# Sharing one pool between operands and activations, and keeping whole weight sets in DRAM, in a two-layer hybrid decoder trunk

**Profile.** How to read it: one execution, slowest core, us unless ns; L and a number is a source line. 1 busy time by engine, 2 the same in 40 slices (tenths; PEclk the granted TensorE clock), 3 DMA queues, 4 the chain that set the end, 5 groups by cost and what they waited for, 6 DMA issues and landing times.

```text
span 4812.6 us, 92156 instructions; the slowest of 8 cores (4754.4 to 4812.6 us)
## 1 busy us (share of the span) xinstructions
PE 4521.1 (94%) x27484; PEld 2174.6 (45%) x27484; DVE 3501.8 (73%) x7198; ACT 2359.9 (49%) x4597; POOL 977.9 (20%) x1547
## 2 busy tenths in 40 slices
PE   7879999999988999999979999999998999999999
PEld 3334445454444444444434545454444444444434
DVE  7667686867867767777657786767777867777676
ACT  3234556565534554355534555465645544556222
POOL 2112222221223122231122221121122231211000
PEclk9989999999999999999999999999999999999999
DMA  8988657654997558884586656544666887554655
GB/s 187 238 246 229 198 177 242 206 170 145 260 235 207 182 181 250 222 226 167 171 252 195 186 197 207 198 154 160 216 206 201 216 232 236 189 172 157 204 192 188
DMA packets 408758, 974.34 MB, mean 202 GB/s; under 512 B 46256, under 2 KB 46512, under 8 KB 408272
## 3 DMA queue, kind: packets, MB, share of 16 engines
q1 hardware_dynamic: 364592, 883.53, 55.2%
q0 software_dynamic: 43680, 84.92, 12.3%
HBM read 800.40 MB, written 252.76 MB: 219 GB/s over the span
## 4 chain that ended last, share of the span: by engine, by line
PE 78%; DMA 12%; issue 3%; DVE 3%; POOL 1%; ACT 1%; SPq 1%; DVEq 0%; ACTq 0%; POOLq 0%
PE ps L602 77%; DMA XP<-xd 2%; DMA GP<-xd 2%; DMA XM<-xd 1%; DMA xd<-XP 1%; DMA XP<-xT 1%; DMA W<-w2a 1%; DMA W<-w 1%; SPq L647 1%; DVE XP L620 1%; ACT ETP L611 1%; DVE XO L620 1%; DMA W<-s 0%; DVE MX L620 0%; DMA s<-W 0%
## 5 line engine op out<-in xcount | busy, mean ns | idle before, releaser
L602 PE MATMUL ps<-XO,W 128*128 128x512 f16 x9856 | 2317.3, 380 | 43.9 <-ACT ps L610 15.9
L602 PEld LDWEIGHTS ps<-XO,W 128*128 128x128 f16 x9856 | 925.2, 98 | 1074.8 <-issue 98.3
L602 PE MATMUL ps<-GP,W 128*128 128x512 f16 x4928 | 1193.0, 387 | 105.6 <-DVE XP L620 63.1
L611 ACT ACTIVATE ETP<-ps,RQK 128x512 bf16<-128x512 f32 (+1 forms) x1072 | 649.8, 638 | 237.0 <-PE ps L602 228.6
L620 DVE SCALAR_TENSOR_TENSOR XP<-ps,XP 128x512 f32<-128x512 f32 x768 | 519.0, 688 | 338.4 <-PE ps L602 264.6
L602 PEld LDWEIGHTS ps<-GP,W 128*128 128x128 f16 x4928 | 462.9, 99 | 638.4 <-issue 178.9
L611 ACT ACTIVATE FT<-ps 128x512 f16<-128x512 f32 x704 | 419.9, 596 | 596.6 <-PE ps L602 439.3
L602 PE MATMUL ps<-MX,WM 128*128 128x512 f16 x2944 | 695.4, 384 | 17.8 <-DVE MX L620 9.0
L620 DVE SCALAR_TENSOR_TENSOR FT<-FT,ps 128x512 f16<-128x512 f16 x704 | 481.7, 684 | 240.9 <-ACT FT L611 229.9
L618 DVE TENSOR_TENSOR W<-W 128x512 f16<-128x512 f16 (+2 forms) x1200 | 547.3, 465 | 93.0 <-DMA W<-s 38.1
L637 POOL TENSOR_SCALAR_AFFINE_SELECT ETP<-ETP 128x512 bf16<-128x512 bf16 x364 | 253.4, 699 | 1408.2 <-ACT ETP L611 1405.7
(11 more groups left out here) (159 smaller groups left out, 4014.5 us busy)
## 6 DMA issues: line engine op xcount, KB each, us to landing
W<-s SPq DMA_DIRECT2D x264, 640.0 KB, 5.1
XP<-xd SPq DMA_DIRECT2D x480, 256.0 KB, 6.8
xd<-XP SPq DMA_DIRECT2D x384, 256.0 KB, 6.4
XM<-xd SPq DMA_DIRECT2D x256, 256.0 KB, 5.8
s<-W SPq DMA_DIRECT2D x88, 640.0 KB, 7.9
WM<-swin SPq DMA_DIRECT2D x210, 256.0 KB, 5.0
W<-s SPq DMA_DIRECT2D x48, 960.0 KB, 6.7
W<-w POOLq DMA_DIRECT2D x176, 256.0 KB, 9.0
```

What stands on the lines that cost most here:

```text
L602: inst = e.matmul(out, lhsT=lhsT, rhs=rhs, start=st, stop=sp_, skip_group_check=True)
L611: return e.activation(func=func, **a)
```

**Old kernel.**

- time, median: 4813.41 us
- the profiled execution: its own time: 4813.68 us
- its span, slowest of eight cores: 4812.6 us (cores 4754.4 to 4812.6)
- mean granted TensorE clock, that core: 0.979
- TensorE matmul busy: 4521.1 us, 94%
- VectorE busy: 3501.8 us, 73%
- ScalarE busy: 2359.9 us, 49%
- GpSimd busy: 977.9 us, 20%
- moved by DMA: 974.34 MB, mean 202 GB/s

**Computes.**

```python
def swiglu(h, w1, w3, w2):
    return (jax.nn.silu(h @ w1) * (h @ w3)) @ w2

for l in range(DEPTH):                                   # DEPTH = 2
    h = rms_norm(x, ffn1_norm[l])
    x = x + 0.5 * swiglu(h, ffn1_w1[l], ffn1_w3[l], ffn1_w2[l])
    h = rms_norm(x, mix_norm[l])
    x = x + token_mixing(h, w_in[l], ...)                # sparse attention, gated conv, banded attention, pooling
    h = rms_norm(x, ffn2_norm[l])
    x = x + 0.5 * swiglu(h, ffn2_w1[l], ffn2_w3[l], ffn2_w2[l])
```

**Change tried.** Three things. (1) XO and GP become one pool of 71 pages. (2) The next half-step's two quadrants with its first 512 channels, B11 and B12, are made beside the W13 pairs of the second group (pair 3 or 4 of its five), and the rest one W2 set earlier; x for those two quadrants always goes through the XP pages, where half of it went through GP pages. The first half-step's operands are placed in another order. (3) Of 22 W13 tiles, the ten of the second group (index 12 and up) are stored and loaded with all seven blocks, 896 KB in place of 640 KB, so that later loads need no subtract. The function warp, rewritten, still maps every position to itself, because all densities are 1.

```diff
-G2R = 1.0
+DENS = (1.0, 1.0, 1.0, 1.0)
 STO = 5
+FULL = lambda k: k[0] == "s13" and k[3] >= 12
-EARLY = 2
+QE = 6
+T34P = -0.5
...
-    s13 = dr("s13", [L, 2, NFC, 128, 512 * STO], F16)
+    s13 = dr("s13", [L, 2, NFC, 128, 512 * 7], F16)
...
-        XO = pool("XO", 28, 512, F16)
-        GP = pool("GP", 42, 512, F16)
+        GP = pool("GP", 71, 512, F16)
+        XO = GP
...
-                    if tiles is None and (j % 2 == 0):
+                    if tiles is None and (j % 2 == 0 and hk == 2):
                         xt = GP.tile(2)
...
-                    for x in ((("rs", 1), ("quad", 1, 1), ("rs", 2), ("quad", 1, 2)), (("T1",), ("quad", 2, 1)), (("quad", 2, 2), ("T2",)), (("T34",),))[i]:
+                    for x in ((("rs", 1), ("quad", 1, 1)), (("rs", 2), ("quad", 1, 2)), (("T1",), ("quad", 2, 1)), (("quad", 2, 2), ("T2",)), (("T34",),))[i]:
                         part(*x)
...
             def loadw(w, raw, stored, key):
                 n = (7 * w + 511) // 512
+                sto = 7 if FULL(key) else 5
...
-                    if STO > 5:
+                    if sto > 5:
                         sm("dve", 5, 0, 2, ALU.subtract)
-                    if STO > 6:
+                    if sto > 6:
                         sm("dve", 6, 3, 5, ALU.subtract)
                     if (hf == 0) != late:
-                        dma(stored, lambda: wt.ap(0, STO * w), STO * w / 4, wblocks(wt, range(STO)), [key])
+                        dma(stored, lambda: wt.ap(0, sto * w), sto * w / 4, wblocks(wt, range(sto)), [key])
...
                 else:
-                    dma(lambda: wt.ap(0, STO * w), stored, STO * w / 4, [key], wblocks(wt, range(STO)))
+                    dma(lambda: wt.ap(0, sto * w), stored, sto * w / 4, [key], wblocks(wt, range(sto)))
                     setpos(-60)
-                    if STO < 6:
+                    if sto < 6:
                         sm(WENG, 5, 0, 2, ALU.subtract)
-                    if STO < 7:
+                    if sto < 7:
                         sm(WENG, 6, 3, 5, ALU.subtract)
...
-            g1 = w13_group(0, early() if EARLY == 0 else ())
-            w2_group(0, g1, False, early() if EARLY == 1 else [])
-            g2 = w13_group(1, early() if EARLY == 2 else ())
+            g1 = w13_group(0)
+            w2_group(0, g1, False, [])
             nxt, part = prep_next()
-            w2_group(1, g2, True, [lambda j=j: part(j) for j in range(4)] if part is not None else [])
+            side = list(early())
+            if part is not None:
+                side += [lambda: None] * (QE - len(side)) + [lambda: part(0), lambda: part(1)]
+            g2 = w13_group(1, side)
+            w2_group(1, g2, True, [lambda j=j: part(j) for j in range(2, 5)] if part is not None else [])
...
         xo, part = prep_ffn(0, 0, 0, 0, tiles)
+        G.pos = -0.6
         for n in (1, 2):
             for f in stats_from_x(0, n - 1, [tiles[(n - 1, kc)] for kc in range(8)]):
                 f()
             part("rs", n)
-            part("quad", 1, n)
-            if n == 2:
-                part("T1")
-            part("quad", 2, n)
+        G.pos = -0.5
+        part("quad", 1, 1)
+        part("quad", 2, 1)
+        G.pos = -0.55
+        part("quad", 1, 2)
+        part("T1")
+        part("quad", 2, 2)
         part("T2")
+        G.pos = T34P
         part("T34")
```

More of the change, by code:

```diff
@@ L889, in load13 @@
             def load13(i):
-                return loadw(512, w13[l, fi, i], s13[l, fi, i], ("s13", l, fi, i))
+                k = ("s13", l, fi, i)
+                return loadw(512, w13[l, fi, i], s13[l, fi, i, :, 0:512 * (7 if FULL(k) else 5)], k)
             def load2(g, j):
@@ L1541, in mixer_stream @@
             return out
-        G2F = 1.0 - 140.0 / 924
+        cuts = (0.0, 336.0 / 924, 504.0 / 924, 784.0 / 924, 1.0)
+        mass = [d * (b - a) for d, a, b in zip(DENS, cuts, cuts[1:])]
+        mass = [m / sum(mass) for m in mass]
         def warp(x):
@@ L1547, in warp @@
             u = x - k
-            d1 = (1.0 - G2R * (1.0 - G2F)) / G2F
-            return k + (u / d1 if u < d1 * G2F else G2F + (u - d1 * G2F) / G2R)
+            for i, m in enumerate(mass):
+                if u < m or i == 3:
+                    return k + min(1.0, cuts[i] + (cuts[i + 1] - cuts[i]) * u / m)
+                u -= m
         dens = [FD if k in (4, 6, 12) else 1.0 for k in range(17)]
```

**Predicted.** TensorE, busy 94% of 4812.6 us, was taken to bound the kernel. 4813 less 33 us of waits and 5 of clock, plus 8 of traffic, gave 4783 us, 8 times in 10 between 4740 and 4825.

**Effect.** New time over old: 0.9953, so close to no change.

The change made the kernel faster by about half a per cent: ratio 0.9953 to the kernel before, 95% interval 0.9932 to 0.9974, or 22.6 us of 4813.41 (12.5 to 32.7). The medians of all executions, 4804.05 us after and 5096.82 us before, hold many in which one die or both ran at a lower clock; the ratio leaves these out. In a second set, beside which the experiments ran, it was 0.9922 (0.9892 to 0.9953). Both intervals contain the predicted 4783 us (0.9937).

The account below looks back on a forecast made before the run.

Parts of the forecast that it names:

- Sum: 33 us and 5 us of clock won, 8 us lost, 4783 us.: Whole kernel: 4813 us less 33 of waits and 5 of clock, plus 8 of traffic, gives 4783 us.
- What the change takes away is VectorE work: Later W13 loads: 120 loads and 240 subtracts go, about 110 us or 3% of VectorE's 3502 us.
- a third of about 100 us of waits that VectorE ends goes with the queueing: TensorE outside the first 300 us: less queueing ahead of bank updates takes 33 us off its VectorE-ended waits.
- are only moved: Some 6 us of operand multiplications each time go from the last W2 group to the last W13 pairs, not removed.
- 5 us of clock: TensorE's slower clock just after gaps: 5 us won along with the 33 us of waits.
- Ten larger stores cost up to 11 us in the first half-step, counted as 8: First half-step, queues 0.8 to 0.9 busy: 2.6 MB more stores cost up to 11 us, counted as +8 us.
- The other side, 11 us lost in all four half-steps that read raw weights,: Larger stores delay weight buffers and residual loads, early operand loads crowd XP pages: about 4850 us; slower by over 2%: 0.03.
- the queues have room in the middle: Middle of the kernel: the DMA queues can take the added traffic, 42 MB on 974 MB in all.
- The waits for residual updates: First half-step: TensorE's 27.4 us of waits for VectorE's residual updates (XP) may grow, not shrink.

**Why the size was nearly right and the reason was not.**

The main cause: the gain comes from making two operand quadrants of the next half-step before the last W2 group of the running one, so that their multiplications no longer stand in VectorE's queue ahead of the operations that free TensorE's banks, residual updates above all. VectorE's operand multiplications in the last W2 groups of half-steps 1 to 15 fell from 168.5 to 89.8 us, and TensorE's idle time there from 110.4 to 70.7 us, of which VectorE ended 65.3 before and 42.7 after (mean of the cores). With the joint pool and these early operands alone, half-steps 1 to 15 took 4435.9 us, against 4488.2 before (52 us) and 4435.8 with the seven-block storage added. The storage brought nothing there in sum, and it cost 10.2 us in the first half-step.

- *"Sum: 33 us and 5 us of clock won, 8 us lost, 4783 us."* Direction and sum held: the ratio 0.9953 is 22.6 us (12.5 to 32.7), a second set gave 0.9922. In the two profiles half-steps 1 to 15 won 37.9 us, where 38 were forecast, and the first lost 11.7, where 8 were. That agreement is luck. In the profile of the change cores 0 and 1 had 0.81 of the clock for some 157 us, an estimated 7 us in the mean of the cores (314 us x 0.19 / 8); a second profile of it, without such a stretch, won 47.7. And the credit given to the subtracts stood where the credit for the moved multiplications should have.
- *"What the change takes away is VectorE work", 110 us of subtracts; a third of about 100 us of waits that VectorE ends goes with the queueing.* This is the step that failed. The base was right: VectorE ended 97.1 us of TensorE's waits in half-steps 1 to 15. They fell by 14.5 us, to 82.6, and not by 33. The 240 subtracts did go (880 to 640 of 128x512, 436 ns each, 105 us), but none of them had stood in the last W2 groups, where most of those waits were: their tiles are used up before. With early operands the storage made VectorE wait 74 us longer for TensorE and ScalarE, and the later half-steps in sum got no shorter. Added alone to the kernel before, it made it 24 us longer on the same four cores (4867 against 4842 us in the mean), and TensorE's idle time in the last W2 groups was 102.6 us, near the 110.4 of before. Work taken off an engine that is busy 73% was priced by its average; it had to be priced by the stretch it left.
- *The multiplications "are only moved".* The prediction named the queue ahead of the bank updates, but put the move itself at nothing. The 6 us of them in each half-step are as long after as before, yet moving them, with their loads, is the whole gain. With the larger storage and the joint pool kept but these quadrants made late again, idle time in the last W2 groups was 97.0 us, on the chip where early operands with five-block storage had 49.0. The trace of before shows one such case in full, an 8.70 us stand of TensorE behind two weight subtracts, two operand multiplications, two of the mixer, and their late loads; the operand multiplications took 3.2 us of it, more than half of that waiting for x.
- *5 us of clock.* Near, or too small. TensorE's busy time, in which a lower clock costs, fell by 4.5 us in the profile of the change (4514.8 to 4510.3 us, mean of the cores) and by 13.5 in the second (4501.3). In the case shown, the five matmuls behind the gap of 8.70 us took 2.29 us where five had taken 1.24 ahead of it, so that gap cost more than its length.
- *Ten larger stores cost up to 11 us in the first half-step, counted as 8.* Right in size, and the storage is what costs it: 10.2 us by the two kernels that differ in the blocks alone; the start order changed 1.3 us. That the bytes do it is not shown. 2.6 MB at about 240 GB/s would take 11 us, but each larger store must also wait for two more subtracts, and the DMA queue waited 36.4 us for weight sums and differences there with seven blocks and 17.9 with five (slowest core, from 170 us on). The waits for residual updates did shrink (27.4 to 14.9 us between 130 and 300 us), but others took their place.
- *The other side, 11 us lost in all four half-steps that read raw weights,* did not come: in the other three (steps 4, 6 and 12) the kernels with seven and with five blocks took 965.6 and 963.3 us in sum. That the queues have room in the middle is not the reason: in these three half-steps the DMA engines of the slowest core were busy 0.91 to 0.94 of the time with seven blocks, in the first 0.92. No run tells what is.

What stays open: with five blocks the last W2 groups idle less (49.8 against 68.8 us), and the other groups more (109.0 against 90.9). The sums agree and no run tells why; so the subtracts may have stood where VectorE had slack, or their going may win 18 us of TensorE's time where they stood and the larger loads lose as much elsewhere. How much of the gain is the place of the multiplications and how much their x is not separated: in the same edit that x came to go through XP pages alone and the other operands were made one W2 set earlier, and VectorE's waits for x in GP pages in the last W2 groups fell from 32.9 to 8.0 us. Whether the quadrants could be made early with two separate pools was not tried; on its own the joint pool won nothing.

**What to carry to other kernels.**

Before crediting work that is taken off a partly idle engine, look at where that work stood and at what the engine waited for there: if it waited for the bound engine, the time can become more waiting. Where an engine works its queue off in order, as VectorE does in the timeline shown, the place of an operation can count where its length does not: here 105 us of subtracts taken off won nothing over 15 half-steps, and 79 us of multiplications moved out of the stretch where updates free banks, with their loads, won about 52 us. The Trainium skill, "Perfetto Trace Analysis", Optimization Strategy, says that a gap that repeats can mean too little memory to allocate the next tile; here the larger pool alone did not close the gap (97.0 us of idle time), the move did.

**What the runs showed of the hardware.**

One of the chips granted TensorE a lower clock than the others throughout, for all kernels run on it: cores at 0.945 to 0.973 with early operands and five blocks, where the same two settings had 0.982 to 0.989 on another chip (there with the old start order). The clock there was not evenly lower: it was 0.81 in many pieces of at most 15.2 us, 689 us of a core's 4822 in the mean, and the trace from the other chip has no such piece. The last half-step, whose instructions differ little between these kernels, took 220.7 us in the mean of the cores there and 209.0 us on the other. A plain comparison of times across chips would have shown this as an effect of the kernel; kernels of one chip, cut into stretches and read against each other, did not.
